# A gain load on another queue, and the last four token tiles scaled in halves on two engines

## The chip, the cores and the metric

One core of a Trainium2 chip runs the program. The metric is the time of one execution on the device in microseconds; three runs of the kernel before are shown below. One more execution was taken by the hardware profiler, and all rows in this document come from such profiled executions.

## What is computed

One decoder layer over 1024 tokens with 1024 features, 16 meta tokens ahead of them. The change touches only its first norm and its last one:

```
def rmsnorm(x, g):
    y = xf * lax.rsqrt(jnp.mean(xf * xf, axis=-1, keepdims=True) + RMS_EPS)
    return (y * g).astype(x.dtype)

def hybrid_layer(h, ...):
    u = rmsnorm(h, norm1_g)
    proj = u @ w_in                      # then attention and recurrence heads
    h = h + mix                          # mix = heads' outputs @ w_out
    u2 = rmsnorm(h, norm2_g)
    ffn = (jax.nn.silu(u2 @ w_gate) * (u2 @ w_up)) @ w_down
    return h + ffn

def reference(x, ...):
    h = hybrid_layer(...)
    h = rmsnorm(h, final_norm_g)
    return h[:, BLOCK:, :]
```

## The kernel before

The program is written engine by engine; each engine's instructions run in the order of the code, and semaphores (`signal`s) tie them together. Tokens are worked on in tiles of 128 rows (`TT` = 8 tiles of x and one of 16 meta rows), features in halves `T0` (columns 0 to 511) and `T1` (512 to 1023). For matrix products each fp32 operand is split into a high part (a copy to fp32r, made by ScalarE) and a low part (the difference, made by VectorE), and three matmuls stand for one product.

**Head.** GpSimd's first instruction loads the first norm's weights, `gain` (L1360), one HBM row of 4 KB written to all 128 partitions, 512 KB in SBUF. SyncE loads x tiles 0 to 3, then weight chunk A0 in two loads, then x tiles 4 to 7 and the meta rows (L1269, L506). For each tile ScalarE takes the sum of squares and the root (`Norm.stats`, L444, L447), VectorE the reciprocal and the product with `gain` (`Norm.scale`, L459, L462; it waits for `gain1` at L1737), TensorE transposes (L478), and ScalarE and VectorE write the high and low parts (L454, L470). Behind tile 3 ScalarE copies the high part of A0 (L511) and VectorE takes its low part (L529). TensorE then starts the projections (L348 to L350). `small` holds the one-column statistics (`ssq`, `std`, `rstd`).

**Tail.** The down product goes through 77 steps `q`, 11 for each of seven products (`DOWN`; a variant of Strassen's scheme). For each step SyncE loads two blocks, ScalarE makes their high parts (`f_high`, `down_high`), VectorE their low parts (`f_low` L2017, `down_low` L2022). `down_add` (L2073) adds a finished PSUM bank into `h_back`, the residual rows, which are called `h_first` (tiles 0 to 5) and `h_last` (6, 7) in the rows. The last four steps are done token tile by token tile: TensorE finishes token tile 4, then 5, 6, 7 (12 matmuls each). Tiles 4 to 7 have their columns `T1` finished with product 4 of `DOWN`, so their squares over `T1` are taken early (`late_square`) and folded into the bias of the root (`late_eps`, L2099 at q = 71). Only `T0` comes from the last product. Then for each tile: add, square of `T0` and root on ScalarE (`final_stats`, L1713, L1716), reciprocal and scaling of the whole row on VectorE (`final`, L2079, L2083) into one of two buffers `out_stage` (part of `h_res`), and one 512 KB store by SyncE (`store_out`, L1349). `stored[s]` counts the stores of a buffer, by 16 each; VectorE waits on it before it writes the buffer again. The final norm's weights are loaded into the same `gain` buffer early in the down product (`gain3`).

## Time and profile before

| | us |
|---|---|
| median of 3 runs | 1339.32 |
| lowest and highest | 1339.05, 1339.97 |
| the profiled execution's own time | 1340.47 |
| its span | 1338.5 |
| its TensorE busy | 1281.2 |
| its VectorE busy | 904.1 |
| its ScalarE busy | 571.1 |
| its GpSimd busy | 87.9 |

The profiled execution's own time contains 1.97 us that lie around the span. All times of rows count from the span's start. PE is TensorE, DVE VectorE, ACT ScalarE, POOL GpSimd, SP SyncE; a q behind an engine's name is its sequencer or queue. L numbers are lines of the kernel before.

### The profile page before, as it was taken

To read this page: it belongs to the slowest core of one execution; us is meant where nothing else is said; L and a number is where in the kernel's file an instruction comes from. 1 tells how busy PE (TensorE), PEld (TensorE's weight loads), DVE (VectorE), ACT (ScalarE), POOL (GpSimd) and SP (SyncE) were. 2 spreads that over 40 slices of the span, in tenths; PEclk is the share of its full clock that TensorE was granted. 3 is DMA by queue.
4 is the path that set the end of the run, shared out by engine and by line. 5 is a ranking of instruction groups with operands and counts; after the bars stand their busy time and mean duration, and the time that the engine had idled before them with its cause. 6 is when DMAs were issued, how large, how long until landed. Compare 5 with 4: busy or idle time off the path is not lost. (4 is left out here: it accounts for less than half of the span.)

```text
span 1338.5 us, 23354 instructions
## 1 busy us (share of the span) xinstructions
PE 1281.2 (96%) x9240; PEld 1058.0 (79%) x9240; DVE 904.1 (68%) x1560; ACT 571.1 (43%) x1098; POOL 87.9 (7%) x144
## 2 busy tenths in 40 slices
PE   5999999999899999969999999999999999999997
PEld 4888989898666767648888888888888888788886
DVE  5376868683587556684578777777777766665555
ACT  6422333322476455672446333333333333554443
POOL 4000000000000000001000111111111111100000
PEclk8999999999999999989999999999999999999999
DMA  6211111111002010006312445444544457886663
GB/s 207 63 32 33 32 33 33 33 33 33 1 2 64 1 33 2 33 2 230 117 47 68 166 145 178 167 137 148 181 162 161 136 180 267 313 316 192 195 172 126
DMA packets 98795, 149.69 MB, mean 112 GB/s; under 512 B 6768, under 2 KB 55920, under 8 KB 98688
## 3 DMA queue, kind: packets, MB, share of 16 engines
q1 hardware_dynamic: 88784, 115.17, 26.6%
q0 software_dynamic: 9904, 33.05, 7.0%
q8 instruction: 74, 1.21, 0.4%
q14 instruction: 33, 0.27, 0.1%
HBM read 108.08 MB, written 40.11 MB: 111 GB/s over the span
## 5 line engine op out<-in xcount | busy, mean ns | idle before, releaser
L348 PE MATMUL ps<-a_hi,w_hi 128*128 128x352 f32 (+2 forms) x576 | 208.1, 361 | 7.5 <-DVE a_lo L470 2.9
L349 PE MATMUL ps<-a_lo,w_hi 128*128 128x352 f32 (+2 forms) x576 | 200.2, 348 | 0.0
L350 PE MATMUL ps<-a_hi,w_lo 128*128 128x352 f32 (+2 forms) x576 | 200.1, 347 | 0.0
L348 PEld LDWEIGHTS ps<-a_hi,w_hi 128*128 128x128 f32 x576 | 109.3, 190 | 20.2 <-DVE a_lo L470 3.3
L350 PEld LDWEIGHTS ps<-a_hi,w_lo 128*128 128x128 f32 x576 | 109.3, 190 | 8.4
L349 PEld LDWEIGHTS ps<-a_lo,w_hi 128*128 128x128 f32 x576 | 109.6, 190 | 7.2
L2177 PE MATMUL ps<-a_hi,w_hi 128*128 128x512 f32 x276 | 107.5, 389 | 0.0
L2179 PE MATMUL ps<-a_lo,w_hi 128*128 128x512 f32 x276 | 107.4, 389 | 0.0
L2180 PE MATMUL ps<-a_hi,w_lo 128*128 128x512 f32 x276 | 107.4, 389 | 0.0
L1234 DVE TENSOR_TENSOR_SCAN beta<-beta,ones 128x272 f32<-128x272 f32 (+5 forms) x112 | 92.9, 871 | 15.0 <-ACT beta L1180 15.0
L2265 PE MATMUL ps<-a_hi,w_hi 128*128 128x512 f32 x248 | 96.6, 389 | 1.3 <-DVE a_lo L2022 1.3
L2267 PE MATMUL ps<-a_lo,w_hi 128*128 128x512 f32 x248 | 96.5, 389 | 0.0
L2268 PE MATMUL ps<-a_hi,w_lo 128*128 128x512 f32 x248 | 96.5, 389 | 0.0
L2177 PE MATMUL ps<-t_hi,w_hi 128*128 128x512 f32 x212 | 82.5, 389 | 0.0
L2179 PE MATMUL ps<-t_lo,w_hi 128*128 128x512 f32 x212 | 82.5, 389 | 0.0
L2180 PE MATMUL ps<-t_hi,w_lo 128*128 128x512 f32 x212 | 82.5, 389 | 0.0
L529 DVE TENSOR_TENSOR w_lo<-w_raw,w_hi 128x2048 fp32r<-128x2048 f32 (+1 forms) x20 | 37.3, 1864 | 63.3 <-ACT w_hi L511 63.2
L1253 DVE COPY probs_t<-ps 128x384 f32<-128x384 f32 (+2 forms) x44 | 25.3, 575 | 63.6 <-PE ps L1026 63.5
L1046 PE MATMUL ps<-probs_t,bv 128*64 128x128 f32 x576 | 45.4, 289 | 16.4 <-ACT mixed L1191 5.8
L1180 ACT ACTIVATE beta<-ps 128x272 f32<-128x272 f32 (+5 forms) x112 | 46.5, 488 | 34.2 <-PE ps L1014 27.6
L2179 PEld LDWEIGHTS ps<-a_lo,w_hi 128*128 128x128 f32 x276 | 51.8, 188 | 10.8
L2177 PEld LDWEIGHTS ps<-a_hi,w_hi 128*128 128x128 f32 x276 | 51.8, 188 | 10.7
(315 smaller groups left out, 2763.6 us busy)
## 6 DMA issues: line engine op xcount, KB each, us to landing
f_spill<-h_res SPq DMA_DIRECT2D x77, 256.0 KB, 2.1
w_raw<-in_w_in_dram SPq DMA_DIRECT2D x24, 512.0 KB
w_raw<-in_w_gate_dram SPq DMA_DIRECT2D x11, 1024.0 KB, 6.2
h_res<-in_w_up_dram SPq DMA_DIRECT2D x11, 1024.0 KB, 5.3
gain<-in_w_down_dram POOLq DMA_DIRECT2D x44, 256.0 KB, 3.3
w_raw<-f_spill SPq DMA_DIRECT2D x39, 256.0 KB, 3.3
d_spill<-h_res POOLq DMA_DIRECT2D x22, 256.0 KB, 4.5
d_spill<-gain POOLq DMA_DIRECT2D x22, 256.0 KB, 5.1
```

The costliest lines, as they stand in the source:

```text
L348: nc.tensor.matmul(psum, wh, ah, start=k == 0, stop=False)
L349: nc.tensor.matmul(psum, wh, al, start=False, stop=False)
L350: last = nc.tensor.matmul(psum, wl, ah, start=False, stop=k == KT - 1)
L1046: last = nc.tensor.matmul(dst, v, probs_t[:, par, i * P:(i + 1) * P], start=hi == width and i == 0, stop=lo == 0 and i == len(tiles) - 1)
L1180: nc.scalar.activation(beta[:, par, buf, cols], bank(2 * par + n % 2, w), ACT.Sigmoid, scale=-SB_SCALE).then_inc(beta_done.sem, 1)
L1234: nc.vector.tensor_tensor_scan(c, c, ones[:, 0:1].to_broadcast([P, hi - lo]), begin, ALU.mult, ALU.mult).then_inc(scanned.sem, 1)
L2177: nc.tensor.matmul(psum, wh[:, c], yh[:, k], start=start and k == 0, stop=False, skip_group_check=not start)
L2179: nc.tensor.matmul(psum, wh[:, c], yl[:, k], start=False, stop=False, skip_group_check=not start)
L2180: last = nc.tensor.matmul(psum, wl[:, c], yh[:, k], start=False, stop=k == UNIT - 1, skip_group_check=not start)
L2265: nc.tensor.matmul(psum, fh[:, a], wh, start=k == 0 and not goes_on, stop=False, skip_group_check=goes_on)
L2267: nc.tensor.matmul(psum, fh[:, a], wl, start=False, stop=False, skip_group_check=goes_on)
L2268: return nc.tensor.matmul(psum, fl[:, a], wh, start=False, stop=stop, skip_group_check=goes_on)
```

## The change

Two things. First, the load of the first norm's `gain` is no longer GpSimd's first instruction but ScalarE's. Second, tiles 4 to 7 of the last norm: at q = 71 VectorE multiplies their `T1` columns by the final gain in place (their squares have been taken by then, and nothing is added to them any more). After the reciprocal VectorE scales only `T0`, with `gain`, and ScalarE scales `T1` by a copy whose scale is the tile's column of `rstd` (`scale_late`). SyncE stores the two halves apart, `T1` first. `STORED` holds what `stored[s]` must count before tile t may write its buffer; `e_root` now also counts ScalarE's halves.

```
+STORED = {2: 16, 3: 16, 4: 32, 5: 32, 6: 64, 7: 64, TT: 96}
@@
                 def store_out(t):
-                    sp.wait_ge(e_norm.sem, e_norm.done(t + 1))
-                    sp.dma_start(out2[t * P:(t + 1) * P, :], out_stage[t % 2]).then_inc(stored[t % 2].sem, 16)
+                    rows = slice(t * P, (t + 1) * P)
+                    if t < UNIT:
+                        sp.wait_ge(e_norm.sem, e_norm.done(t + 1))
+                        sp.dma_start(out2[rows, :], out_stage[t % 2]).then_inc(stored[t % 2].sem, 16)
+                    else:
+                        sp.wait_ge(e_root.sem, e_root.done(2 * t - 2))
+                        sp.dma_start(out2[rows, T1], out_stage[t % 2][:, T1]).then_inc(stored[t % 2].sem, 16)
+                        sp.wait_ge(e_norm.sem, e_norm.done(t + 1))
+                        sp.dma_start(out2[rows, T0], out_stage[t % 2][:, T0]).then_inc(stored[t % 2].sem, 16)
...
                 for st in stored:
-                    sp.wait_ge(st.sem, 16 * TT // 2)
+                    sp.wait_ge(st.sem, STORED[TT])
@@ gpsimd
-                pool.dma_start(gain[:], norm1_g[0:1, :].to_broadcast([P, D])).then_inc(gain1.sem, 16)
@@ scalar
+                act.dma_start(gain[:], norm1_g[0:1, :].to_broadcast([P, D])).then_inc(gain1.sem, 16)
                 act.wait_ge(eps_set.sem, 2)
...
+                def scale_late(t):
+                    s = t % 2
+                    act.wait_ge(e_inv.sem, e_inv.done(t + 2))
+                    act.wait_ge(stored[s].sem, STORED[t])
+                    nc.scalar.activation(out_stage[s][:, T1], h_back[t][:, T1], ACT.Copy, scale=rstd[:, s:s + 1])\
+                        .then_inc(e_root.sem, 1)
...
                 for t in range(TT):
                     final_stats(t)
+                    if t >= UNIT:
+                        scale_late(t)
@@ vector, final(t)
-                    dve.wait_ge(e_root.sem, e_root.done(t + 1))
+                    dve.wait_ge(e_root.sem, e_root.done(t + 1 if t < UNIT else 2 * t - 3))
...
-                        dve.wait_ge(stored[s].sem, 16 * (t // 2))
-                    nc.vector.scalar_tensor_tensor(out_stage[s], h_back[t], rstd[:, s:s + 1], gain[:],
-                                                   ALU.mult, ALU.mult).then_inc(e_norm.sem, 1)
+                        dve.wait_ge(stored[s].sem, STORED[t])
+                    cols = slice(0, D) if t < UNIT else T0
+                    nc.vector.scalar_tensor_tensor(out_stage[s][:, cols], h_back[t][:, cols], rstd[:, s:s + 1],
+                                                   gain[:, cols], ALU.mult, ALU.mult).then_inc(e_norm.sem, 1)
@@ vector, q == 71
                         dve.wait_ge(e_sum.sem, e_sum.done(4))
+                        dve.wait_ge(gain3.sem, 16)
+                        for t in range(UNIT, TT):
+                            nc.vector.tensor_tensor(h_back[t][:, T1], h_back[t][:, T1], gain[:, T1], ALU.mult)
                         nc.vector.tensor_scalar(late_eps, late_ssq, 1.0 / D, EPS, ALU.mult, ALU.add)\
                             .then_inc(e_inv.sem, 1)
-                dve.wait_ge(gain3.sem, 16)
```

Where the instructions stand. ScalarE's order over the last two token tiles; first before, then after (L1713 and L1728 are the squares, L1716 and L1731 the roots, L1714 the new half):

```order
L1713 ACTIVATE h_res,small<-h_last 128x512 [waits dn_add,e_inv,e_norm]
L1716 ACTIVATE small<-small 128x1 [waits e_sum]
L1713 ACTIVATE h_res,small<-h_last 128x512 [waits dn_add,e_inv,e_norm]
L1716 ACTIVATE small<-small 128x1 [waits e_sum]
L1265 UNCONDITIONAL_BRANCH
```

```order
L1728 ACTIVATE h_res,small<-h_last 128x512 [waits dn_add,e_inv,e_norm]
L1731 ACTIVATE small<-small 128x1 [waits e_sum]
L1714 ACTIVATE h_res<-h_last,small 128x512 [waits stored0,e_inv]
L1728 ACTIVATE h_res,small<-h_last 128x512 [waits dn_add,e_inv,e_norm]
L1731 ACTIVATE small<-small 128x1 [waits e_sum]
L1714 ACTIVATE h_res<-h_last,small 128x512 [waits stored1,e_inv]
L1266 UNCONDITIONAL_BRANCH
```

One half stands behind each root, ahead of the next tile's square.

VectorE around q = 71; first before, then after (L2017 and L2034 are `f_low`, L2022 and L2039 `down_low`, L2099 and L2120 `late_eps`):

```order
L2017 TENSOR_TENSOR w_lo<-h_res,w_hi 128x512 [waits fd_hi]
L2022 TENSOR_TENSOR a_lo<-h_res,a_hi 128x512 [waits wd_hi]
L2099 TENSOR_SCALAR small<-small 128x4 [waits e_sum]
L2017 TENSOR_TENSOR w_lo<-w_raw,w_hi 128x512 [waits fd_hi]
L2022 TENSOR_TENSOR a_lo<-w_raw,a_hi 128x512 [waits wd_hi]
L2073 TENSOR_TENSOR h_first<-h_first,ps 128x512 [waits dn_done]
```

```order
L2034 TENSOR_TENSOR w_lo<-h_res,w_hi 128x512 [waits fd_hi]
L2039 TENSOR_TENSOR a_lo<-h_res,a_hi 128x512 [waits wd_hi]
L2119 TENSOR_TENSOR h_first<-h_first,gain 128x512 [waits gain3,e_sum]
L2119 TENSOR_TENSOR h_first<-h_first,gain 128x512
L2119 TENSOR_TENSOR h_last<-h_last,gain 128x512 x2
L2120 TENSOR_SCALAR small<-small 128x4
L2034 TENSOR_TENSOR w_lo<-w_raw,w_hi 128x512 [waits fd_hi]
L2039 TENSOR_TENSOR a_lo<-w_raw,a_hi 128x512 [waits wd_hi]
```

Four products stand between the two low parts of step 71 and those of step 72.

ScalarE's first instructions; first before, then after (L444 and L445 are the squares of x tile 0):

```order
L1440 UNCONDITIONAL_BRANCH [waits barrier_Pool_Activation_PE_DVE_SP_release]
L1444 ACT_TABLE_LOAD
L1444 ACTIVATE small<-small 128x1 [waits eps_set]
L444 ACTIVATE x_sq,small<-mixed 128x1024 [waits n1_normed,x_came0]
L447 ACTIVATE small<-small 128x1 [waits n1_summed]
```

```order
L1447 UNCONDITIONAL_BRANCH [waits barrier_Pool_Activation_PE_DVE_SP_release]
L1449 DMA gain<-in_norm_g_dram 128x1024
L1452 ACT_TABLE_LOAD
L1452 ACTIVATE small<-small 128x1 [waits eps_set]
L445 ACTIVATE x_sq,small<-mixed 128x1024 [waits n1_normed,x_came0]
L448 ACTIVATE small<-small 128x1 [waits n1_summed]
```

The load stands ahead of the table load.

## Rows read from the trace of the kernel before

**Rows 1.** The page's slices: busy tenths and granted TensorE clock, 40 equal slices.
```profile
PE   5999999999899999969999999999999999999997
...
PEclk8999999999999999989999999999999999999999
```

**Rows 2.** The chain of waits from 1321.5 on: start us, us, what.
```profile
1322.15 0.70 DVE h_first L2073
...
1322.96 0.73 ACT h_res L1713 x2
...
1324.04 0.17 DVE small L2079
...
1324.24 1.28 DVE h_res L2083
```

**Rows 3.** Timeline of TensorE, last matmuls of tiles 4 and 7: start, us, instruction.
```profile
1321.73 0.39 PE L2268 MATMUL ps<-a_hi,ring_more 128*128 128x512 f32 x1
...
1329.89 0.39 PE L2268 MATMUL ps<-a_hi,ring_more 128*128 128x512 f32 x1
```

**Rows 4.** Timeline of VectorE: scaling of tile 6, add and reciprocal of tile 7.
```profile
1330.80 1.28 DVE L2083 SCALAR_TENSOR_TENSOR h_res<-h_last,small,gain 128x1024 f32<-128x1024 f32 x1
1332.00 0.68 DVE L2073 TENSOR_TENSOR h_last<-h_last,ps 128x512 f32<-128x512 f32 x1
1333.88 0.16 DVE L2079 RECIPROCAL small<-small 128x1 f32<-128x1 f32 x1 [1.20 <-ACT small L1716]
```

**Rows 5.** Stores: issues with KB and us to landing; the last one; all eight.
```profile
f_spill<-h_res SPq DMA_DIRECT2D x77, 256.0 KB, 2.1
...
out_dram<-h_res SPq DMA_DIRECT2D x8, 512.0 KB, 2.6
...
L1349 SPq DMA_DIRECT2D out_dram<-h_res x1: 333/333/333, 1335.4 to 1335.4; - x1
...
DMA to landing us min/median/max: 2.6/2.6/3.5
```

**Rows 6.** Groups by line and shape: count, busy us, mean ns, idle before.
```profile
L908 DVE SCALAR_TENSOR_TENSOR mixed<-mixed,small,ps 128x512 f32<-128x512 f32 x8 | 5.9, 741 | 2.6 <-PE ps L687 2.6
...
L1161 ACT ACTIVATE a_hi<-mixed 128x512 fp32r<-128x512 f32 x16 | 11.0, 809 | 4.7 <-DVE mixed L1120 4.6
...
L1655 ACT ACTIVATE w_hi<-h_norm 128x512 fp32r<-128x512 f32 x15 | 9.3, 622 | 0.2
```

**Rows 7.** Timeline of the head, all engines: start us, us, instruction, idle before.
```profile
5.71 0.29 ACT L447 ACTIVATE small<-small 128x1 f32<-128x1 f32 x1
...
8.81 0.16 DVE L459 RECIPROCAL small<-small 128x1 f32<-128x1 f32 x1 [7.58 <-DMA gain<-in_norm_g_dram]
...
15.67 1.91 ACT L511 ACTIVATE w_hi<-w_raw 128x2048 fp32r<-128x2048 f32 x1
...
22.55 0.66 PE L348 MATMUL ps<-a_hi,w_hi 128*128 128x352 f32 x1 [2.94 <-DVE a_lo L470]
```

**Rows 8.** Timeline of VectorE behind q = 71 and at the last low part.
```profile
1296.65 0.68 DVE L2017 TENSOR_TENSOR w_lo<-w_raw,w_hi 128x512 fp32r<-128x512 f32 x1
...
1309.28 0.69 DVE L2022 TENSOR_TENSOR a_lo<-w_raw,a_hi 128x512 fp32r<-128x512 f32 x1 [0.83 <-ACT a_hi L1663]
```

**Rows 9.** DMA rate in each of 40 us from 0; x tile 4's load.
```profile
GB/s 0 41 254 360 393 303 340 337 278 222 265 296 290 306 362 418 414 401 397 164 2 181 336 313 218 0 0 0 0 0 16 0 0 8 0 0 0 0 0 0
...
L1269 SPq DMA_DIRECT2D mixed<-in_x_dram x1: 3902/3902/3902, 7.4 to 7.4; - x1
...
DMA to landing us min/median/max: 8.9/8.9/8.9
```

**Rows 10.** Stretches: us, busy (x) by engine, granted clock, DMA share, GB/s.
```profile
17.00:18.00 1.00, 0.32 (x2) 0.35 (x3) 0.92 (x2) 1.00 (x2) 0.00 (x0) 0.63 1.01 401
...
22.00:27.00 5.00, 4.45 (x15) 4.45 (x16) 3.12 (x6) 1.58 (x4) 0.00 (x0) 0.50 0.65 173
27.00:28.00 1.00, 1.00 (x7) 1.00 (x6) 0.00 (x0) 0.00 (x0) 0.00 (x0) 0.75 0.00 0
```

## The prediction

> **What bounds the kernel now.** I read the page's slices first: TensorE is busy in nine tenths or more of nearly all of them, and falls short at the two ends and for one slice in the middle [rows 1]. An edit off its path is worth something only where TensorE waits. Then the chain of waits from 1321.5 us on. There the reader is to see one loop, run four times for token tiles 4 to 7: VectorE adds PSUM into `h_back` at 1322.15, ScalarE squares half a row at 1322.96 and takes the root, VectorE inverts at 1324.04 and scales the whole row from 1324.24 on [rows 2]. The adds of tiles 4 and 7 start at 1322.15 and 1332.00 [rows 2, 4], so a tile costs (1332.00 - 1322.15) / 3 = 3.28 us. The last matmuls of the same two tiles start at 1321.73 and 1329.89 [rows 3], so TensorE needs only (1329.89 - 1321.73) / 3 = 2.72 us for one. The tail is bound by the loop, not by TensorE. Behind it lies one store: issued at 1335.4, landed 2.6 us later [rows 5], which is 1338.0; the span ends at 1338.5.
>
> At the head I read the timeline. ScalarE's root of token tile 0 starts at 5.71 and takes 0.29 us, but VectorE's first reciprocal starts at 8.81, released by the load of `gain` [rows 7]: 2.8 us of waiting for 512 KB. The first projection matmul starts at 22.55, and ahead of it ScalarE copies weight chunk A0 at 15.67 [rows 7]; VectorE's low part of A0, its scaling of tile 4 and its low part of tile 2 follow one upon the other from there to the matmul.
>
> **Tail, the cadence.** In the new loop VectorE scales 512 columns instead of 1024. No row has this form with both inputs in SBUF; the nearest is the same operation on 128x512 with one input in PSUM, 0.741 us [rows 6]. The add behind a 1.28 us scaling starts 1332.00 - 1330.80 = 1.20 us after it [rows 4] (successive instructions overlap by 0.08), so the next add now starts 0.741 - 0.08 = 0.66 us after the scaling. The scaling starts 1324.24 - 1322.15 = 2.09 us after its add [rows 2], and that part is unchanged. One tile then costs 2.09 + 0.66 = 2.75 us, against TensorE's 2.72: loop and TensorE arrive together, and nothing below 2.72 is to be had. ScalarE is no obstacle: its new half starts about when VectorE's does and needs 0.62 us as a copy of this shape, or 0.81 as the slowest 128x512 copy [rows 6], and its next square is not due before 2.75 + 0.81 us after the add. Tile 7's add moves from 1332.00 to 1322.15 + 3 x 2.75 = 1330.40. **Gain 1.60 us**, between 1.57 (half a scaling of 0.75) and 1.69 (TensorE's pace).
>
> **Tail, the last tile.** I count from its reciprocal. In before it starts at 1333.88 [rows 4], the store is issued at 1335.4 (1.5 later) and lands 2.6 after that: 4.12 us. In after, VectorE's half ends 0.20 + 0.74 = 0.94 us after the reciprocal starts. ScalarE's half starts 0.28 after it (0.16 for the reciprocal, 0.12 from VectorE to ScalarE, as between add and square) and ends at 0.90, or at 1.09 with the slow copy; I take 0.90, since a plain SBUF tile is copied in 0.62. SyncE issues the ScalarE half at 0.94 and, 0.33 us of issuing later, the other at 1.27. A 256 KB store lands 2.1 us after its issue and a 512 KB one 2.6 [rows 5]. So the first half is down at 3.04 and the second not before 1.27 + 2.1 = 3.37; but both halves move the bytes of the old single store, which took 2.6 from its issue, so I take 0.94 + 2.6 = 3.54. Upper bound: the second issue takes 2.6 by itself, 3.87. **Gain 4.12 - 3.54 = 0.58 us**, from 0.25 to 0.75. The tail as a whole gives 2.2 us, 1.8 to 2.4.
>
> The scale of the new ScalarE instruction is a column of `rstd`, one value for each partition, and no row of before has a 128x512 ScalarE instruction with such an operand. The Trainium skill (ScalarE: Activation LUTs, What ACT_TABLE_LOAD costs) puts each such pointer operand at about 93 ns; by an estimate from that page the sum would be 0.1 us smaller, and no run here shows it yet.
>
> **Early multiplication.** Four 128x512 products on VectorE at q = 71, just ahead of the low part at 1296.65 [rows 8]. 4 x 0.60 (0.68 less 0.08 of overlap) = 2.4 us more ahead of `f_low(72)`. Cover: TensorE needs that block when step 72 starts. The four tail steps take 4 x 2.72 = 10.9 us and end at 1330.3, so they start at 1319.4 and step 72 at 1316.7: 20 us of cover. Behind it on VectorE lie the low parts and adds of q = 72 to 76, on SyncE the loads that wait for them. The last low part, at 1309.28 [rows 8], would still be 7.7 us ahead of the 1319.4 at which TensorE waits for it if the whole 2.4 us stayed. ScalarE, which waits for the adds of P3 in tiles 0 to 3, works there ahead of tile 4 and then waits for TensorE. `gain3` is loaded within the first steps of the down product. Cost zero; if the cover were gone, 2.4 us.
>
> **Store slots.** VectorE and ScalarE now both wait on `stored[s]`. Tile 6 reuses tile 4's slot: its scaling starts 2 x 2.75 + 2.09 = 7.59 us after tile 4's add, the second store of tile 4 is issued 3.15 after it, so a landing of up to 4.4 us is free. Output stores took 2.6, at most 3.5 [rows 5].
>
> **Head.** The load of `gain` leaves GpSimd (issued at 1.3) for ScalarE's queue, where it is the first instruction and starts near 0.8, as ScalarE's table load does now. That table load and the copy of `eps` come about 0.4 us later, hidden by the wait for x; GpSimd's constants come 0.7 us earlier, which nobody waits for. What it costs: while it runs, x tile 0 gets only a share of the DMA engines. The GB/s row has one entry for each microsecond [rows 9]; its first five sum to 1.05 MB, which is x tile 0 and `gain` together, so both are moved by 5.0. Its entries reach 4.19 MB (`gain`, the two loads of A0, five x tiles) at 15.3, and x tile 4, the last of these, landed at 7.4 + 8.9 = 16.3 [rows 9]: a load lands 1.0 us after its last byte. So x tile 0 and `gain` are there by 6.0, the root is done at 7.4 and the first scaling starts at 7.6 instead of 9.01. But A0's copy can't follow that far, since the weights wait in SyncE's queue behind x tiles 0 to 3. The entries reach 3.67 MB (the same less x tile 4) at 13.95, so the weights landed at 15.0. ScalarE would be free for the copy before 14.5: x tile 3 lands at about 11.4 by the same sums (2.62 MB at 10.4), and a square, a root and two copies out of PSUM behind it are some 2.6 us, an estimate from their like. So the copy goes from 15.67 to 15.0, and the first projection with it: **gain 0.7 us**. Bounds: 0 if the weights landed at 15.67, 1.2 if earlier `gain` bytes bring them by 14.5. From 22.55 on TensorE has hardly a gap and the rest shifts along.
>
> The clock touches this: TensorE's granted clock was 0.50 from 22 to 27 us, the 1.2 GHz level, and rose to 2.4 GHz within the next microsecond [rows 10]. If it rises at the same moment as before, 0.7 us more at the lower level is worth 0.35.
>
> **Sum.** Against the profiled execution: 1340.47 - 1.60 - 0.58 - 0.7 = 1337.6 us. That run lies 1.15 above the median; against the median 1339.32 - 2.9 = **1336.4 us**. A measurement tells apart about 0.2%, 2.7 us, so the forecast stands at that border.
>
> **Rivals.** (a) The head gives nothing or half, because the weights or the clock hold it: 1339.3 - 2.2 - (0 to 0.35), about 1337.0. For: the weights' landing is inferred from sums. Against: x tile 4 fits the same sums. (b) The queue change saves no transfer time, only the start of the load: 1.3 - 0.8 = 0.5 us at the first scaling and at most as much at the projection, 1339.3 - 2.2 - 0.5 = 1336.6. The Trainium skill (DMA: Bandwidth & Descriptors, Issuing engines are not separate DMA queues) says that DMAs of all issuing engines share the same 16 engines and that spreading them saves only issue time; by that rule this rival holds. (c) The lower clock ends earlier. It is half the higher one, so the 5 us of work at it, 22.55 to 27.5, can shrink by 2.5 at most; with all of it 1336.4 - 2.5 = 1333.9, with half 1335.2. (d) Tile 4's stores hold tile 6: decides from a landing of 4.4 us on; at 5.4 the time is 1337.4. Against: no output store took over 3.5. (e) Slower than before: transposes and first projections meet the clock differently, and a second stretch at 1.2 GHz as long as the first (from within 17 to 18 until within 27 to 28 [rows 10]) costs at most 5 us: 1341.4. It ends above before from 5.8 us of added low clock on. Against: the granted clock is full in all slices but the first ones and one [rows 1].
>
> **Numbers.** Forecast 0.50, (a) 0.23, (b) 0.10, (c) 0.10, (d) 0.03, (e) 0.04. The range must hold 8 in 10: forecast, (a), (b), (d) and the near half of (c), 1335.0 to 1337.7. Faster by over 0.2% means below 1336.64: four fifths of the forecast, (c), half of (b) and little of (a), 0.56. Slower by over 0.2%: 0.03, most of (e). Within: 0.41.
>
> **What would show it.** Right: adds of tiles 4 to 7 spaced 2.72 to 2.76; a VectorE scaling of 0.74 and a ScalarE one of 0.62 to 0.81 side by side; the last landing 3.5 after the last reciprocal; first reciprocal near 7.4; A0's copy near 15.0, idle until its DMA; first projection near 21.9; no wait of TensorE after 1296. Wrong: a tile spacing near 3.2, a store wait inside the loop, or a first projection at 22.5 or below 21.3.

## The result, and the profile after

The changed kernel takes 1337.73 us (median of 17 runs); the kernel before, run beside it, takes 1339.92 (17 runs; the three runs on which the forecast rests gave 1339.32). The ratio is 0.9985 with a 95% interval of 0.9978 to 0.9992, so it is 2.0 us faster, 1.1 to 2.9. One of the 17 runs of the kernel before took 1446.27 us; it is left out of the ratio, and without it their median is 1339.8. The forecast was 1336.4 with a range of 1335.0 to 1337.7: the time lies 0.03 us above that range, and the gain is 2.0 to 2.2 us where 2.9 were forecast. It is below the 0.2% that was set as the border of "faster".

The two profiled executions are 1340.47 us (span 1338.5) and 1338.22 us (span 1336.4), 2.25 us apart. In the slices of the page after only the clock of the first one and TensorE's share of the last one differ from [rows 1]:

```profile
PE   5999999999899999969999999999999999999998
...
PEclk9999999999999999989999999999999999999999
```

The first slice is not a difference in speed: at the end of this section the matmuls of the head run as slowly in after as in before, and the clock row does not show it.

The tail, in the timeline of the changed kernel (start us, us, instruction, idle time before it and what ended it). These lines answer to [rows 2 to 4]: L2090 is the add of tiles 4 to 7, L2096 the reciprocal, L2101 VectorE's scaling, L1714 ScalarE's, L1355 and L1357 the two stores.

```profile
1321.70 0.39 PE L2288 MATMUL ps<-a_hi,ring_more 128*128 128x512 f32 x1
...
1322.13 0.69 DVE L2090 TENSOR_TENSOR h_first<-h_first,ps 128x512 f32<-128x512 f32 x1 [2.34 <-PE ps L2288]
1324.88 0.68 DVE L2090 TENSOR_TENSOR h_first<-h_first,ps 128x512 f32<-128x512 f32 x1
1327.63 0.68 DVE L2090 TENSOR_TENSOR h_last<-h_last,ps 128x512 f32<-128x512 f32 x1
...
1329.86 0.39 PE L2288 MATMUL ps<-a_hi,ring_more 128*128 128x512 f32 x1
...
1330.37 0.68 DVE L2090 TENSOR_TENSOR h_last<-h_last,ps 128x512 f32<-128x512 f32 x1
...
1332.25 0.16 DVE L2096 RECIPROCAL small<-small 128x1 f32<-128x1 f32 x1 [1.20 <-ACT small L1731]
1332.45 0.72 ACT L1714 ACTIVATE h_res<-h_last,small 128x512 f32<-128x512 f32 x1 [0.23 <-DVE small L2096]
1332.45 0.75 DVE L2101 SCALAR_TENSOR_TENSOR h_res<-h_last,small,gain 128x512 f32<-128x512 f32 x1
1333.19 0.33 SPq L1355 DMA_DIRECT2D out_dram<-h_res  x1
1333.57 0.43 SPq L1357 DMA_DIRECT2D out_dram<-h_res  x1
```

The adds stand 2.75 us apart, where they stood 3.28 apart. Tile 4's starts at the same time as before (1322.13 against 1322.15), so everything ahead of it has brought 0.02 us in this pair of executions. Tile 7's has moved from 1332.00 to 1330.37, by 1.63. From the last reciprocal to the end of the span it was 1338.5 - 1333.88 = 4.62 us and is 1336.4 - 1332.25 = 4.15. So the whole 2.1 us between the two spans is in this tail.

The stores (grouped by line: count, issue time in ns, first and last start; then us to landing), against [rows 5]:

```profile
L1355 SPq DMA_DIRECT2D out_dram<-h_res x4: 332/332/333, 1325.0 to 1333.2; - x4
...
DMA to landing us min/median/max: 2.0/2.0/2.1
...
L1357 SPq DMA_DIRECT2D out_dram<-h_res x4: 431/432/433, 1325.3 to 1333.6; - x4
...
DMA to landing us min/median/max: 2.3/2.3/2.4
```

The second store of a pair needs 0.3 us more than the first, and its issue 0.43 us instead of 0.33. The last one lands 2.4 us after its issue, at 1333.57 + 2.4 = 1336.0.

The early products and the last low part, against [rows 8]:

```profile
1296.26 1.29 DVE L2119 TENSOR_TENSOR h_first<-h_first,gain 128x512 f32<-128x512 f32 x2
1297.46 1.29 DVE L2119 TENSOR_TENSOR h_last<-h_last,gain 128x512 f32<-128x512 f32 x2
...
1298.73 0.68 DVE L2034 TENSOR_TENSOR w_lo<-w_raw,w_hi 128x512 fp32r<-128x512 f32 x1
...
1309.25 0.69 DVE L2039 TENSOR_TENSOR a_lo<-w_raw,a_hi 128x512 fp32r<-128x512 f32 x1 [0.83 <-ACT a_hi L1671]
```

Four products, 2.4 us; the next low part is 2.08 us later than before, the last one is back at its old time, and TensorE waits for nothing from there to the end.

The head in the timeline, against [rows 7]:

```profile
6.39 1.06 ACT L445 ACTIVATE x_sq<-mixed 128x1024 f32<-128x1024 f32 x1 [3.66 <-DMA mixed<-in_x_dram]
...
7.98 0.16 DVE L460 RECIPROCAL small<-small 128x1 f32<-128x1 f32 x1 [6.74 <-ACT small L448]
...
15.34 1.91 ACT L512 ACTIVATE w_hi<-w_raw 128x2048 fp32r<-128x2048 f32 x1 [0.16 <-DMA w_raw<-in_w_in_dram]
...
22.22 0.66 PE L349 MATMUL ps<-a_hi,w_hi 128*128 128x352 f32 x1 [2.95 <-DVE a_lo L471]
```

x tile 0's load and its landing, by its line:

```profile
L1270 SPq DMA_DIRECT2D mixed<-in_x_dram x1: 392/392/392, 0.8 to 0.8; - x1
...
DMA to landing us min/median/max: 5.6/5.6/5.6
```

And the DMA rate in each of the first 40 us, against [rows 9]:

```profile
GB/s 0 41 213 270 295 377 411 266 196 357 345 303 291 309 359 406 414 410 410 160 57 254 343 297 109 0 0 0 0 0 16 0 0 8 0 0 0 0 0 0
```

`gain` no longer holds the first reciprocal; x tile 0 does. `gain` lands 5.7 us after its issue, at 6.5, where it took 7.5 us and landed at 8.8 in before. The x tiles pay for it: tile 0's square started at 4.53 in before and starts at 6.39 now. Tiles 1, 2 and 3 landed at 5.9, 9.4 and 11.6 in before and land at 8.1, 10.4 and 11.7 now. In the sums of the two rates the delay is made up by 11 us, and nothing is gained behind it: up to 14 us they give 3.69 MB in before and 3.67 in after. The first reciprocal comes 0.83 us earlier (7.98 against 8.81), A0's copy and the first projection only 0.33 us. And those 0.33 are gone seven microseconds later. In before a projection matmul takes 0.50 us where the granted clock is 0.50 (1.2 GHz), and 0.32 where it is 1.00 (2.4 GHz). In after the matmuls take the same two lengths, but the recorded clock does not follow them (stretch; the clock is the third number from the end):

```profile
22.00:27.00 5.00, 4.78 (x16) 4.79 (x17) 2.78 (x6) 1.25 (x3) 0.00 (x0) 1.00 0.56 150
```

It says 1.00 over matmuls of 0.50 us, where before has 0.50 over the same ones [rows 10]. So for after, and for each profile below whose clock row says 1.00 here, the moment of the rise is read from the lengths of the matmuls alone. In after the lengths change here

```profile
27.66 0.49 PE L349 MATMUL ps<-a_hi,w_hi 128*128 128x352 f32 x1
...
28.16 0.32 PE L351 MATMUL ps<-a_hi,w_lo 128*128 128x352 f32 x1
```

and in before, of which these are two more lines, here

```profile
27.12 0.50 PE L348 MATMUL ps<-a_hi,w_hi 128*128 128x352 f32 x1
...
27.62 0.32 PE L350 MATMUL ps<-a_hi,w_lo 128*128 128x352 f32 x1
```

The rise to the higher level came near 27.5 us in before, by both signs, and near 28.0 in after, by the lengths. The transposes of token tile 4, which follow the first projection, start at 28.77 in before and at 28.80 in after.

### The profile page after: what moved, and what is told of

It reads as the page before. It is cut to its first block and busy times, and to the rows that moved or that the text cites. A ratio compares the mean times of both kernels' runs of the same rounds, so it can differ in the third digit from the quotient of the medians.

```text
span 1336.4 us, 23370 instructions
## 1 busy us (share of the span) xinstructions
PE 1281.2 (96%) x9240; PEld 1058.6 (79%) x9240; DVE 904.0 (68%) x1564; ACT 574.2 (43%) x1102; POOL 85.9 (6%) x143
```

## The experiments

Where a ratio is given, the kernel before ran beside the changed one on the same chip; its medians there were 1339.2 to 1339.7 us. Experiments 3, 6 and 7 are single executions, read from their traces. Different series ran on different chips.

**1. The head alone.**

```diff
 @blk.gpsimd
-    pool.dma_start(gain[:], norm1_g[0:1, :].to_broadcast([P, D])).then_inc(gain1.sem, 16)
 @blk.scalar
+    act.dma_start(gain[:], norm1_g[0:1, :].to_broadcast([P, D])).then_inc(gain1.sem, 16)
```

> The kernel before with one edit: the load of the first norm's gain is issued by ScalarE's queue. Theory 1 (the gain at the head is real but is given back within 10 us): the trace of the changed kernel has the first projection 0.33 us earlier (22.22 against 22.55), and the granted clock rises 0.45 us later, so that VectorE's work from 29.9 us on stands where it stood before; then this kernel takes the time of before within 0.3 us, ratio 1.0000. Theory 2 (as the prediction had it, with the size corrected): 0.33 us earlier at 22 us is 0.2 to 0.33 us earlier at the end, ratio 0.9998. Theory 3 (the prediction's own number): 0.7 us less, ratio 0.9995. The first projection of its trace says which size is right whatever the clock does; five rounds can exclude theory 3 only barely.

Measured: 1339.03 us against 1339.40, ratio 0.9998 (0.9989 to 1.0007). The first projection starts at 22.02; the transposes of tile 4 start at 28.79, where before has 28.77. The head alone changes nothing that the times can show. The interval is too wide to separate theory 1 from 2, or to exclude 0.7 us by itself; the size is read from the traces (experiment 7).

**2. The tail alone.** The changed kernel with the load of `gain` back on GpSimd's queue.

> The changed kernel with the load of gain back on GpSimd's queue, so that only the tail is changed. Theory 1 (the whole gain is the tail's): 2.1 us less than before, as the two traces differ by 2.08 us from the add of tile 4 to the span's end; ratio 0.9984. Theory 2 (the head passes 0.3 to 0.7 us on to the end): 1.4 to 1.8 us less, ratio 0.9987 to 0.9990. In both the adds of tiles 4 to 7 stand 2.75 us apart, the last reciprocal starts 10.1 us after the add of tile 4, and the first projection starts at 22.5.

Measured: 1337.03 us against 1339.40, ratio 0.9981 (0.9972 to 0.9990), 2.5 us with 1.3 to 3.8. The adds stand 2.75 us apart and the span ends 4.12 us behind the last reciprocal. So the tail brings what the whole change brings. The head did not come out as both theories had it. Its timeline, and behind it the stretch in which the clock rises (busy time by engine, granted clock, DMA share, GB/s):

```profile
8.49 0.16 DVE L460 RECIPROCAL small<-small 128x1 f32<-128x1 f32 x1 [7.25 <-DMA gain<-in_norm_g_dram]
...
22.24 0.66 PE L349 MATMUL ps<-a_hi,w_hi 128*128 128x352 f32 x1 [2.94 <-DVE a_lo L471]
```

```profile
26.00:27.00 1.00, 1.00 (x6) 1.00 (x5) 0.00 (x0) 0.00 (x0) 0.00 (x0) 0.64 0.00 0
```

This is the head of before, and yet its first projection starts at 22.24, not at 22.55. A clock of 0.64 over this microsecond means that it rose near 26.7, 0.8 us earlier than in before. Two executions of the same head differ by as much as the head's gain, and the 22.5 that both theories expected was missed.

**3. What holds A0's copy.** The load of `gain` is left out, and ones are used.

```diff
-    act.dma_start(gain[:], norm1_g[0:1, :].to_broadcast([P, D])).then_inc(gain1.sem, 16)
+    nc.gpsimd.memset(gain[:], 1.0).then_inc(gain1.sem, 16)
```

> The changed kernel without the load of the first norm's gain: the tile is filled with ones instead, so the first norm leaves out its weights, and 512 KB less are moved at the head. It asks what holds the copy of weight chunk A0 at 15.3 us. Theory 1 (the sum of the bytes ahead of it): 0.52 MB at the 0.41 MB per us that the DMA rate reaches there is 1.3 us; A0's weights are there by 14.1, the copy is held by ScalarE's own chain of squares and copies, x tile 0 is squared at 4.5 as in before, and the first projection starts at 21 to 21.4. Theory 2 (the weights' load needs its own time from its issue at 2.9 to 7.8 us, whatever else is under way): the copy stays at 15.1 to 15.3 and the first projection at 22.0 to 22.2.

Measured in one execution (1336.36 us), timeline:

```profile
13.96 1.91 ACT L512 ACTIVATE w_hi<-w_raw 128x2048 fp32r<-128x2048 f32 x1 [0.80 <-DMA w_raw<-in_w_in_dram]
...
20.85 0.66 PE L349 MATMUL ps<-a_hi,w_hi 128*128 128x352 f32 x1 [3.85 <-DVE a_lo L471]
```

With 512 KB less the weights land at 13.96, 1.4 us earlier, and the projection follows by 1.4. That is theory 1 on its main point: what stands ahead of A0 is bytes. Which queue issues them can't change their number. On what holds the copy theory 1 missed: it named ScalarE's own chain, but the copy waits for its DMA by 0.80. In after it waits by 0.16: there ScalarE's chain of squares and copies ends at 15.18, so the chain and the weights hold the copy almost together. Of the six profiles with this head two show such a wait and four show none, with the copy at 14.89 to 15.16. The Trainium skill (DMA: Bandwidth & Descriptors, Issuing engines are not separate DMA queues) says that DMAs of all issuing engines run on the same DMA engines and interleave. The traces agree: with `gain` on ScalarE's queue x tile 0 landed 5.6 us after its issue, with it on GpSimd's 3.7, and without it 3.8.

**4. The store split.** Two engines scale, but each of the last four tiles is stored once.

```diff
-    sp.dma_start(out2[rows, T1], out_stage[t % 2][:, T1]).then_inc(stored[t % 2].sem, 16)
     sp.wait_ge(e_norm.sem, e_norm.done(t + 1))
-    sp.dma_start(out2[rows, T0], out_stage[t % 2][:, T0]).then_inc(stored[t % 2].sem, 16)
+    sp.dma_start(out2[rows, :], out_stage[t % 2]).then_inc(stored[t % 2].sem, 32)
```

> The changed kernel with the halves of tiles 4 to 7 scaled on two engines as there, but stored by one 512 KB store when both are done. This prices the split of the store alone. The prediction took the landing to follow the bytes: issued 0.94 us after the last reciprocal and 2.6 us on the way, 3.54, the same as with two stores; then the span ends as far behind the last reciprocal as in the changed kernel, 4.15 us, or earlier by the 0.05 that two stores cost there. Rival (the first half's head start counts): the whole store can only start when both halves are there, as the first half does anyway, but two stores of 256 KB overlap their fixed part; then one store is 0.2 to 0.3 us slower, 4.4 us, ratio to before 0.9987. The cadence of 2.75 us stays in both.

Measured: 1336.81 us against 1339.20, ratio 0.9983 (0.9974 to 0.9992).

```profile
1330.19 0.17 DVE L2095 RECIPROCAL small<-small 128x1 f32<-128x1 f32 x1 [1.20 <-ACT small L1730]
...
1331.22 0.35 SPq L1356 DMA_DIRECT2D out_dram<-h_res  x1
```

The span ends at 1334.3, 4.11 us behind the reciprocal: as with two stores, 4.15. One store is issued 0.1 us later than the first of two (1.03 behind the reciprocal instead of 0.94) and the span ends as early. Splitting the store brings nothing that 0.1 us could show; splitting the scaling brings it all.

**5. Two stores side by side.** The ScalarE half of the last tile is stored by ScalarE's own queue.

```diff
+    act.wait_ge(e_root.sem, e_root.done(2 * TT - 4))
+    act.dma_start(out2[(TT - 1) * P:TT * P, T1], out_stage[(TT - 1) % 2][:, T1])\
+        .then_inc(stored[(TT - 1) % 2].sem, 16)
```

> The changed kernel, but the ScalarE half of the last tile is stored by ScalarE's own queue, so that the two last stores are issued side by side instead of one after the other by SyncE (1333.19 and 1333.57). Theory 1 (the last landing follows the second issue): both are issued near 1333.3 and land 2.3 us later, 0.3 to 0.4 us less, ratio to before 0.9982. Theory 2 (both stores share the DMA engines, so that only bytes count): the landing stays 0.0 to 0.1 us from where it is, 1335.9 in the changed kernel's trace.

Measured: 1337.39 us against 1339.40, ratio 0.9984 (0.9976 to 0.9993). Its timeline, and the DMA view of its last 13 us (KB each, median us to landing):

```profile
1331.38 0.16 DVE L2100 RECIPROCAL small<-small 128x1 f32<-128x1 f32 x1 [1.20 <-ACT small L1732]
...
1332.33 0.40 ACTq L1749 DMA_DIRECT2D out_dram<-h_res  x1
1332.36 0.33 SPq L1358 DMA_DIRECT2D out_dram<-h_res  x1
```

```profile
out_dram<-h_res ACTq DMA_DIRECT2D x1, 256.0 KB, 2.6
```

Both stores are issued within 0.03 us, counted from the reciprocal 0.3 us earlier than the second one of after. But ScalarE's takes 2.6 us to land and SyncE's 2.8, where the first of two in a row took 2.0 to 2.1, and the span ends 4.22 us behind the reciprocal. As one store, two in a row or two side by side, the 512 KB end the span 4.11, 4.15 and 4.22 us behind it. That is theory 2, and fits the sum of bytes once more.

**6. How far the cover of the early products reaches.** Each is done five times over.

```diff
-    for t in range(UNIT, TT):
-        nc.vector.tensor_tensor(h_back[t][:, T1], h_back[t][:, T1], gain[:, T1], ALU.mult)
+    for k in range(5 * UNIT):
+        t = UNIT + k % UNIT
+        if k >= UNIT:
+            dve.wait_ge(gain1.sem, 16 + k - UNIT + 1)
+        nc.vector.tensor_tensor(h_back[t][:, T1], h_back[t][:, T1], gain[:, T1], ALU.mult)\
+            .then_inc(gain1.sem, 1)
```

> The changed kernel with the four early products done five times over, 16 more products of 0.60 us, 9.6 us, ahead of the low parts of step 72 on VectorE (the last four tiles' right halves come out scaled by the fifth power of gain). Theory 1 (VectorE has slack of its own there, which takes in the delay): the low part of step 72 moves by 9.6 us to about 1308.3, still ahead of step 72 on TensorE at 1316.7, the later low parts follow one another without the idle time they have now, TensorE waits for none of them and the time is that of the changed kernel. Theory 2 (nothing is caught up, as the prediction's bound had it): the last low part moves from 1309.25 by 9.6 to 1318.9 and is just in time, and the scalings of tiles 0 to 3 behind it are late by the same: tile 4's add at 1322.13 comes up to 2 us later and so does the end.

Measured in one execution (1339.45 us), timeline of VectorE:

```profile
1307.91 0.68 DVE L2034 TENSOR_TENSOR w_lo<-w_raw,w_hi 128x512 fp32r<-128x512 f32 x1
...
1315.72 0.68 DVE L2039 TENSOR_TENSOR a_lo<-w_raw,a_hi 128x512 fp32r<-128x512 f32 x1
...
1323.20 0.68 DVE L2090 TENSOR_TENSOR h_first<-h_first,ps 128x512 f32<-128x512 f32 x1
...
1328.28 0.75 DVE L2101 SCALAR_TENSOR_TENSOR h_res<-h_first,small,gain 128x512 f32<-128x512 f32 x1 [0.29 <-DVE small L2096]
```

Neither theory holds in full. The low part of step 72 is 9.2 us late, the last low part 6.5, so 2.7 us are caught up in idle time; TensorE waits for none of them. But VectorE then comes to tile 4's add without the idle time of 2.34 us that it has in after: that add starts at 1323.20, 1.07 us later than in after. At 1181 us this execution had been 0.46 us ahead, so 12.0 us of products cost 1.5. Part of it is a wait of 1.05 us of tile 2's scaling for the store of tile 0, which is late as well; in after that wait is 2.01 us long. The last line shows a further 0.3 us at tile 5's scaling. So 2.4 us are free. By this one execution the real cover is not TensorE's need for the low parts but the idle time of VectorE ahead of tile 4's add: 12.0 - 1.5, some 10 us in all.

**7. The same two programs, profiled once more.**

> The kernel before, unchanged, profiled a second time, to see how much of its head and of the clock differs between two executions of the same program. Theory 1 (the clock rises and dips at moments free of the program, and the loads of the head land some tenths of a us earlier or later): the first projection starts between 22.1 and 22.6, and from it to the transposes of token tile 4 TensorE takes another value between 5.3 and 6.8 us than the 6.22 of the first profile; the span differs by up to 2 us from 1338.5, and the difference arises at the head, near 350, between 485 and 610 and at 1153 us, nowhere else. Theory 2 (a program has its own clock pattern): 22.55, 6.2 and 1338.5 within 0.1 us come back. In both the tail takes 16.35 us from the add of tile 4 to the span's end.

> The changed kernel, unchanged, profiled a second time. Theory 1 (as for the kernel before): first projection between 22.0 and 22.25 as in the five profiles with this head so far, 5.3 to 6.8 us from it to the transposes of tile 4 instead of 6.58, the span up to 2 us from 1336.4. Theory 2: 22.22, 6.58 and 1336.4 come back within 0.1 us. In both the tail takes 14.27 us from the add of tile 4 to the span's end.

Measured: before 1340.94 us, span 1339.0; after 1337.63 us, span 1335.8. From tile 4's add to the end of the span it is 16.4 us in before (1322.62 to 1339.0) and 14.3 in after (1321.54 to 1335.8): the tail's 2.1 us come back to within 0.1. The head does not: the projection of after starts at 21.79, below the 22.0 to 22.25 that theory 1 allowed and 0.43 from the first profile. For every profile but the two of experiment 9, the start of the first projection, the start of tile 4's transposes, and the difference, in which TensorE always does the same 24 matmuls:

| kernel | projection | transposes | between |
|---|---|---|---|
| before | 22.55 | 28.77 | 6.22 |
| before, again | 22.41 | 29.00 | 6.59 |
| tail alone | 22.24 | 28.22 | 5.98 |
| after | 22.22 | 28.80 | 6.58 |
| after, again | 21.79 | 28.44 | 6.65 |
| head alone | 22.02 | 28.79 | 6.77 |
| two stores side by side | 22.24 | 27.59 | 5.35 |
| one store | 22.02 | 27.78 | 5.76 |
| products five times | 22.05 | 28.18 | 6.13 |
| no load of `gain` | 20.85 | 27.53 | 6.68 |
| low part first (below) | 20.66 | 26.51 | 5.85 |
| low part first, one store | 20.56 | 27.18 | 6.62 |

The three heads with `gain` on GpSimd's queue start the projection at 22.40 on average, the six with it on ScalarE's queue at 22.06 (rows 4 to 9): the queue change is worth 0.34 us there. The single values meet (22.24 stands in both groups), and on one chip the difference was 0.62 (the pair of this experiment), on another 0.00 to 0.22. Behind it come 5.35 to 6.77 us for the same work. That spread of 1.4 us is the moment at which the clock rises. The recorded clock puts it near 27.5, 26.7 and 26.0 in before, tail alone and one store, whose transposes start at 28.77, 28.22 and 27.78. The six profiles with the head of after, the same instructions in the same order, hold both ends of the spread, 5.35 and 6.77, so it is not the head's code that sets it. One program twice differed by less, 0.37 (before) and 0.07 (after). At the transposes the two groups average 28.66 and 28.26, over values that spread by 0.8 and 1.2; so whether the gain is kept on average stays open, and a single pair of profiles can show anything from a loss of 0.6 us to a gain of 1.4.

**8. A version that gains more at the head.** The timeline of after says what the first projection waits for: a low part of tile 2 that VectorE does behind tile 4's scaling, 1.2 us. The swap:

```diff
 for t in range(TT + 1):
+    if t == 4:
+        low_part(2)
     scale(t)
-    if 2 <= t < TT:
+    if 2 <= t < TT and t != 4:
         low_part(t - 2)
```

> The changed kernel with one swap on VectorE: the low part of token tile 2 ahead of the scaling of tile 4. The first projection waits for that low part, so it should start 1.2 us earlier, near 21.0 us, whatever DMAs do. Theory 1 (the clock rises at a moment that does not follow the program): the work up to the rise runs at half speed, so of 1.2 us about 0.6 is left behind the rise. Theory 2 (the rise follows TensorE's work by a fixed time): all 1.2 us is left. For the end of the kernel a second question: at 1153 us TensorE waits 1.0 us (1.3 before) for a low part that itself waits for a load, and the two traces, 0.25 us apart ahead of it, agree behind it. If that wait takes in what comes early, the time is that of the changed kernel within 0.3 us (ratio to before 0.9985); if not, 0.6 to 1.2 us less (0.9980 to 0.9976).

> The changed kernel with the low part of token tile 2 ahead of the scaling of tile 4 on VectorE, and one 512 KB store for each of the last four tiles. Both edits have been seen alone: the first starts the first projection 1.4 us earlier, the second left the distance from the last reciprocal to the span's end as it was (4.11 against 4.15). If the moment at which the clock rises is free of the program, the same head again has a spread of about 1 us behind the first projection, and the median is 1.4 to 2 us below the changed kernel, ratio to before 0.9975 to 0.9965. If low_first's 2 us were luck of its five runs, it comes out near 0.9980.

Measured: the swap in the changed kernel, 1335.46 us against 1339.40, ratio 0.9967 (0.9954 to 0.9979); with one store for each tile besides, 1335.07 against 1339.70, ratio 0.9964 (0.9950 to 0.9978). It is the best kernel here, 4.4 to 4.8 us below before. Timeline of the first:

```profile
19.32 1.28 DVE L471 TENSOR_TENSOR a_lo<-ps,a_hi 128x512 fp32r<-128x512 f32 x2
...
20.66 0.66 PE L349 MATMUL ps<-a_hi,w_hi 128*128 128x352 f32 x1 [1.52 <-DVE a_lo L471]
...
26.51 1.91 PE L479 MATMUL ps<-ident,x_norm 128*128 128x128 f32 x16
```

The projection is 1.4 us earlier than the 22.06 of the others, and so on average are the transposes (26.85 against 28.26). That is theory 2's answer, that all of the gain is left behind the rise, but two profiles over a spread of 1.4 us can't decide it. The ratios differ from the changed kernel's by 0.0018 to 0.0021, 2.4 to 2.8 us; the intervals allow 1.4, and what the rest is, if it is there, stays open. The wait of TensorE at 1153 us, 1.3 us in before, 1.0 in after and 0.4 here, takes nothing back: this execution is 3.02 us ahead of before at the last matmul ahead of it and 3.88 at the first one behind.

**9. A0 ahead of x tile 3.** Two versions load the weights one tile earlier on SyncE and put the work of the three engines in the matching order. Here SyncE's and TensorE's part of the first one (a0 and b0 are projections, .0 and .1 their halves, numbers the transposes of a token tile); in the second one TensorE's order begins 0, 1, 2, "a0.0", 3, "a0.1", 4:

```diff
 for t in range(TT):
     sp.dma_start(x_in[:, t], x2[t * P:(t + 1) * P, :]).then_inc(x_came[t].sem, 16)
-    if t == 3:
+    if t == 2:
         load_chunk(sp, ("A", 0))
-for step in (0, 1, 2, 3, "a0", 4, 5, "b0", 6, 7, "a1", 8, "b1", "a2", "b2"):
+for step in (0, 1, 2, "a0", 3, 4, "b0.0", 5, "b0.1", 6, 7, "a1", 8, "b1", "a2", "b2"):
```

> The changed kernel with the head put in another order: weight chunk A0 is loaded ahead of x tile 3, ScalarE copies it and VectorE takes its low part before the squares and the scaling of tile 3, the low part of tile 2 follows at once, and TensorE starts the first projection after the transposes of tiles 0 to 2 (tile 3's come behind it, tile 5's between the halves of the second). Theory 1 (A0's landing is the head's bound and follows the bytes ahead of it): A0 lands 1.3 us earlier, near 14.0, the copy ends at 15.9, the low part at 18.2, the low part of tile 2 at 19.4, and the first projection starts at 19.3 to 19.6 against 22.2; 2.6 to 2.9 us less at 22 us and 1.5 to 3 us at the end, ratio to before 0.9975 to 0.9962. Theory 2 (the x tiles then become the bound): TensorE waits for the transposes or low parts of tiles 3 to 5 between 26 and 34 us and gives back 1 to 2 us of it, ratio 0.998.

> The reordered head once more, with one difference: the transposes of token tile 3 come between the two halves of the first projection instead of behind it. There VectorE sat idle from 22.8 to 26.5 us until TensorE reached those transposes, and TensorE waited 2.4 us for tiles 4 and 5 between 29.5 and 36 us. Theory 1 (that idle time was the whole loss): tile 3 is turned near 24 us, VectorE goes on 2 to 2.5 us earlier, TensorE waits no more before the third projection, and from 45 us on the kernel stands 1.5 to 3 us ahead of the changed one, the spread being that of the clock's rise; ratio to before 0.9975 to 0.9962, with low_first's 0.9967 inside. Theory 2 (VectorE's own sum of low parts and scalings is the bound, 2.5 us per token tile): the waits only move, and less than 1 us is left, 0.998.

Measured: 1337.41 us against 1339.20, ratio 0.9991 (0.9979 to 1.0003), and 1337.50 against 1339.70, ratio 0.9979 (0.9969 to 0.9989). The 12 runs of the first fall into groups: seven at 1334.67 to 1337.63 and five at 1340.79 to 1341.79, slower than the median of before. So its median says little, and what parts the groups stays open: its one trace is of a run at 1337.19. In the first the projection starts at 19.68, 2.5 us earlier than in after, and VectorE and TensorE then wait for one another:

```profile
26.46 1.28 DVE L463 SCALAR_TENSOR_TENSOR x_norm<-mixed,small,gain 128x1024 f32<-128x1024 f32 x1 [3.68 <-PE ps L479]
...
34.29 1.06 PE L479 MATMUL ps<-ident,x_norm 128*128 128x128 f32 x8 [1.32 <-DVE a_lo L471]
```

At A1's low part, which starts at 47.97 in before, it is 1.09 us ahead of before. That is its theory 2: with the first projection moved, the norms of the later tiles become the bound. The second version starts at 19.82, its VectorE waits 2.25 us for the transposes of tile 3 instead of 3.68, and it is 1.44 ahead there: some of the loss, not all of it, so its theory 1 holds in part. The two versions with the swap of experiment 8 are 2.25 and 1.55 us ahead there. Neither reordering beats the swap in its median, but the intervals of the second one and of the swap overlap, and its fastest run, 1333.10 us, is the fastest of this study.

## Why the prediction was right or wrong

**Tail, the cadence: right.** 2.75 us for a tile (forecast 2.75), with VectorE's half at 0.75 (0.741 taken from a row of another kind) and the next add 0.67 behind its start. Tile 7's add moved by 1.63 (1.60). In before it started 2.1 us behind TensorE's last matmul of that tile; now 1330.37 - 1329.86 = 0.51, against 1322.13 - 1321.70 = 0.43 at tile 4.

**Tail, the last tile: right in kind, 0.1 too large.** From the reciprocal to the landing it took 3.7 us (1332.25 to 1336.0) where 3.54 was forecast: the first issue came at 0.94 as forecast, but both halves took 2.8 us from there, not 2.6. Counted to the end of the span the gain is 4.62 - 4.15 = 0.47, inside the stated 0.25 to 0.75. The term "both halves move the bytes of the old single store" is what experiments 4 and 5 bear out. ScalarE's half takes 0.72 us, 0.10 more than the copy of the same shape without a per-partition scale [rows 6]; the Trainium skill (ScalarE: Activation LUTs, What ACT_TABLE_LOAD costs) has about 93 ns for it, and this trace agrees. It cost nothing, since it is no longer than VectorE's half beside it. ScalarE started 0.20 behind the reciprocal, not 0.28.

**Early multiplication and store slots: right.** The cost is nothing, the last low part is at its old time, and no scaling of tiles 4 to 7 waited for a store. The cover was put at the wrong place (experiment 6): it ends at VectorE's own tail, not at TensorE.

**Head: the step that failed.** The failed term is the 0.7 us at the first projection; it measured 0.34 in the mean of nine profiles. The forecast had `gain` and x tile 0 moved by 5.0 us and both there by 6.0, the weights landed at 15.0, and ScalarE free for their copy before 14.5. Three of its readings were wrong:

- The bytes of before's first 5 us were taken to be `gain` and x tile 0. In before `gain` landed only at 8.8 and x tile 1 at 5.9, so tile 1 was among them. In after the rate from 2 to 5 us is 213, 270 and 295 GB/s where it had been 254, 360 and 393 [rows 9], the same bytes are moved only by 5.6, and x tile 0 is there at 6.4.
- ScalarE's chain was put at 14.5 on the strength of x tile 3 landing at 11.4. But tiles 0 to 2 land 1.0 to 2.2 us later than before, the chain of squares and copies runs behind them, and it ends at 15.18.
- The weights were put at 15.0 by "1.0 us after the last byte", a lag taken from x tile 4. The sum of 3.67 MB is reached at 14.0, as forecast, and the copy is released at 15.34: 1.3 us after it.

So the copy moved from 15.67 to 15.34 in this pair, and from 15.52 (three profiles) to 15.17 (the six with this head) on average. The idea that the weights stand behind a sum of bytes that the change doesn't alter is borne out by experiment 3. The 0.7 was the difference between an inferred landing and a copy that in before was held by ScalarE's chain. The measured 0.34 lies in the 0 to 0.35 of rival (a), which gave about 1337.0, and below the 0.5 of rival (b), which gave 1336.6. No run separates how much of it the chain and how much the weights hold.

**The clock.** The forecast named the case that the rise comes at the same moment, worth half of the gain. In the pair of profiles it came 0.5 us later in after, by the lengths of the matmuls, and took all of the 0.33; over the six profiles with this head it moves by more than that (experiment 7). The forecast read the clock from one execution and had no term for a rise that comes later.

**The reference.** 1339.32 was the median of three runs; 17 runs gave 1339.92, or 1339.8 without the one at 1446.27. Forecast minus result is 1.33 us: 0.60 of it is this, the rest is 2.9 of forecast gain against 2.19 between the medians. Of those 0.7 the head explains 0.36 in the mean and the last tile 0.1; what is left, 0.25, is below what 17 runs resolve. The range was too narrow at its upper end, since it took the reference as exact.

Of the other rivals, (d) and (e) did not occur: no store held tile 6, and by the lengths of their matmuls no profile has a second stretch at 1.2 GHz at the head. An earlier end of the lower clock, (c), occurs in single executions (near 26.0 us in one store, near 26.7 in tail alone, which has the head of before); that the change itself moves it is not shown.

## What to carry to other kernels

Where a serial loop of two engines sets the end, sum one round of it, sum what the engine behind it needs, and stop at the larger; halving the longest instruction brought here exactly that difference, while splitting or spreading the last stores brought nothing. A load that is moved to another queue reaches its data earlier only at the price of the loads beside it: add up the bytes ahead of the transfer that the path waits for, and if they are the same, expect little there (here 0.34 us where 0.7 were forecast). Then look at what else stands between that transfer and the first matmul: one swap of two pieces of VectorE's work was worth four times the queue change at the first projection.

## What the runs showed that was not expected

The spread of the changed kernel, 1335.6 to 1339.0 us in one series, has a small number of places. Laid side by side, the profiles run in step to within 0.1 us over hundreds of microseconds and part at the first projection, in some near 350 us, near 490, between 575 and 605, and at the wait at 1153. At the first four the lower level of the clock lasts longer in one execution than in another, or is absent. Near 490 us before has such a stretch, as has every other profile but one; the last kernel of experiment 8 has none (stretches, first before, then that kernel):

```profile
484.00:494.00 10.00, 7.80 (x78) 5.54 (x75) 3.26 (x7) 6.25 (x12) 0.00 (x0) 0.83 0.30 103
```

```profile
484.00:494.00 10.00, 8.33 (x94) 6.30 (x94) 5.28 (x12) 6.10 (x13) 0.00 (x0) 1.00 0.15 60
```

Over these 10 us and the few around them the second gains 1.5 us on the first, as much as most edits discussed here. A single profile of each kernel can't price an edit of half a microsecond ahead of such a place; an edit behind the last of them, as this tail, can be read to 0.1 us from one.

The second of two stores issued in a row took 0.43 us to issue, against 0.33 for the first and for the single store of before, in each profile that has such pairs.
